# One vector add over two PSUM banks instead of two, in the middle down units of a Strassen-Winograd FFN

### What is the reference?

```python
def _ffn_half(x, g, w_gu, w_down):
    h = _rmsnorm(x, g)
    gate, up = jnp.split(h @ w_gu, 2, axis=-1)
    return (jax.nn.silu(gate) * up) @ w_down
...
        for i in range(DEPTH):                       # DEPTH = 2, D_MODEL = 1024, D_FF = 4096
            x = x + 0.5 * _ffn_half(x, norm_g[i, 0], ffn_w_gate_up[i, 0], ffn_w_down[i, 0])
            h = _rmsnorm(x, norm_g[i, 1])
            ...                                      # an SSM mixer in layer 0, a convolution in layer 1
            x = x + m.astype(x.dtype)
            x = x + 0.5 * _ffn_half(x, norm_g[i, 2], ffn_w_gate_up[i, 1], ffn_w_down[i, 1])
        y = _rmsnorm(x, final_norm_g)
```

### What was edited?

The table that lists VectorE's adds of a down unit has, for a mid unit, one entry for P6 and one for P7, each over both banks (544 columns), in place of two entries each over one bank (272 columns). The order of the adds among one another, and that of the products, stays.

```diff
 WADD = {"first": (("P2", 0, 2), ("P6", 0, 1), ("P6", 1, 1), ("P5", 0, 1), ("P5", 1, 1), ("P7", 0, 2), ("P3", 0, 2)),
-        "mid": (("P5", 0, 2), ("P2", 0, 2), ("P6", 0, 1), ("P6", 1, 1), ("P3", 0, 2), ("P7", 0, 1), ("P7", 1, 1)),
+        "mid": (("P5", 0, 2), ("P2", 0, 2), ("P6", 0, 2), ("P3", 0, 2), ("P7", 0, 2)),
         "final": (("P5", 0, 2), ("P6", 0, 1), ("P6", 1, 1), ("P2", 0, 2), ("P7", 0, 1), ("P7", 1, 1), ("P3", 0, 2))}
```

### Where does the old version spend its time?

The page is one execution under the profiler, slowest core; times in us unless marked ns, Lnnn a source line. Parts: engine busy times, 40 slices in busy tenths (PEclk is TensorE's granted clock), DMA queues, the critical chain, the costliest instruction groups (busy, mean ns, idle before and its releaser), DMA issues.

```text
span 3159.9 us, 72869 instructions; the slowest of 8 cores (3157.8 to 3159.9 us)
## 1 busy us (share of the span) xinstructions
PE 3087.3 (98%) x23476; PEld 2251.7 (71%) x23476; DVE 2393.5 (76%) x5323; ACT 1071.0 (34%) x2295; POOL 375.1 (12%) x496
## 2 busy tenths in 40 slices
PE   8999999999999999999999999999999999999998
PEld 5666666666666666787788787878666787878875
DVE  7677767766677757788888888888767688888865
ACT  4222322232322322434344434443311244344325
POOL 0002210002300002000000000000221000000002
PEclk9999999999999999999999999999999999999999
DMA  8754676665476744444444444444344444444444
GB/s 184 161 93 91 113 152 133 119 110 107 84 147 120 132 83 76 75 82 77 78 81 82 74 81 76 83 79 76 67 75 73 76 81 77 79 77 84 82 76 147
DMA packets 197083, 303.56 MB, mean 96 GB/s; under 512 B 97520, under 2 KB 134000, under 8 KB 196720
## 3 DMA queue, kind: packets, MB, share of 16 engines
q0 software_dynamic: 62640, 227.08, 43.8%
q1 hardware_dynamic: 132448, 69.58, 8.8%
q10 hardware_dynamic: 1632, 2.23, 0.3%
HBM read 497.92 MB, written 30.06 MB: 167 GB/s over the span
## 4 chain that ended last, share of the span: by engine, by line
PE 91%; DVE 4%; issue 2%; ACT 1%; POOL 1%; DMA 1%; DVEq 0%; SPq 0%; ACTq 0%; POOLq 0%
PE ps L1075 43%; PE ps L1047 33%; PE ps L1357 11%; PE ps L1502 2%; POOL sb_rstd L947 1%; DVE ps L2049 1%; DVE sb_x L2139 1%; DMA sb_x<-xT 1%; DVE sb_hidw L2053 1%; DVE sb_sum L2104 1%; PE ps L1446 0%; ACT sb_wu L1605 0%; PE ps L1327 0%; PE ps L1459 0%; PE ps L1423 0%
## 5 line engine op out<-in xcount | busy, mean ns | idle before, releaser
L1047 PE MATMUL ps<-sb_xnh,sb_wh 128*128 128x408 f16 (+1 forms) x4944 | 779.8, 318 | 0.3 <-ACT sb_tmp L1751 0.3
L1047 PEld LDWEIGHTS ps<-sb_xnh,sb_wh 128*128 128x128 f16 x4944 | 478.4, 98 | 274.1 <-issue 3.7
L1075 PE MATMUL ps<-sb_T,sb_sum 128*128 128x272 f16 x3648 | 472.1, 279 | 20.0 <-ACT sb_wu L1605 17.9
L923 POOL DMA_DIRECT2D sb_wh<-wpc x331 | 175.7, 531 | 2249.9 <-PE ps L1075 1387.6
L1075 PEld LDWEIGHTS ps<-sb_T,sb_sum 128*128 128x128 f16 x3648 | 354.1, 98 | 94.5 <-issue 29.7
L1991 DVE TENSOR_TENSOR sb_hid<-ps,sb_tmp 128x408 bf16<-128x408 f32 (+1 forms) x312 | 165.7, 534 | 318.0 <-PE ps L1047 229.6
L1751 ACT ACTIVATE sb_tmp<-ps 128x408 f32<-128x408 f32 (+1 forms) x312 | 144.9, 472 | 749.3 <-PE ps L1047 739.5
L1357 PE MATMUL ps<-sb_hid,sb_wbf 128*128 128x408 bf16 (+1 forms) x2400 | 374.2, 317 | 2.9 <-DVE sb_x L2001 2.7
L2139 DVE SCALAR_TENSOR_TENSOR sb_x<-ps,sb_x 128x272 f32<-128x272 f32 (+1 forms) x608 | 323.8, 577 | 56.1 <-PE ps L1075 49.2
L1628 ACT ACTIVATE ps<-ps 128x272 f32<-128x272 f32 x456 | 172.7, 382 | 536.2 <-PE ps L1075 419.0
L1075 PE MATMUL ps<-sb_xnh,sb_wh 128*128 128x272 f16 x2432 | 332.2, 279 | 1.7 <-ACT sb_wsg L1609 1.7
(11 more groups left out here) (245 smaller groups left out, 3705.1 us busy)
## 6 DMA issues: line engine op xcount, KB each, us to landing
sb_wh<-wpc POOLq DMA_DIRECT2D x331, 512.0 KB, 6.1
sb_wbf<-wpc POOLq DMA_DIRECT2D x98, 512.0 KB, 7.0
sb_cs<-w_cs SPq DMA_DIRECT2D x20, 408.0 KB, 6.5
sb_x<-xT SPq DMA_DIRECT2D x8, 544.0 KB, 15.0
w_xs<-sb_xn SPq DMA_DIRECT2D x16, 272.0 KB, 6.6
sb_U<-w_xs SPq DMA_DIRECT2D x128, 34.0 KB, 4.1
sb_xn<-w_ys SPq DMA_DIRECT2D x128, 34.0 KB, 5.7
yT<-sb_x SPq DMA_DIRECT2D x8, 544.0 KB, 2.8
```

The source lines that it names most:

```text
L923: G.dma_start(out=dst[p % NWBF][:, :], in_=self.d_wpc[self.piece_src[p]]).then_inc(self.ld_w[p % NWBF], 16)
L1047: mm = T.matmul(self.bank(g)[:, 0:nsz], w[:, k, :], xn[:, h, k, n0:n0 + nsz], start=(k == 0), stop=(k == KT - 1))
L1075: mm = T.matmul(self.ps[:, base + b, 0:WN], lhs[:, k, :], rhs[k], start=(nm in ("P1", "P5") and k == 0), stop=(k == 3), skip_group_check=True)
```

### How fast was the old version?

| what | value |
|---|---|
| device time, median of 3 runs | 3160.36 us (3159.43 to 3160.77) |
| profiled execution, its time / span of the slowest core | 3161.09 us / 3159.9 us |
| granted TensorE clock, mean of each core | 0.997 to 0.998 |
| PE busy | 3087.3 us (98%) |
| DVE busy | 2393.5 us (76%) |
| ACT busy | 1071.0 us (34%) |
| chain that ended last | PE 91%, DVE 4%, issue 2% |
| L1075 (the Strassen products), share of that chain | 43% |
| L1189 (norm statistics matmul) | 12 matmuls, median 433 ns |

### Did it help?

The kernel now needs 0.83% more time.

The changed kernel took 3189.34 us (median of 4 runs, 3188.56 to 3189.68), the kernel before 3160.51 us (4 runs): a ratio of 1.0083, 95% interval 1.0052 to 1.0114, 28.8 us slower. Some executions, whatever the kernel, are 7 to 18% longer, at a granted clock of 0.81 to 0.94 on one die instead of 0.997, and every median, difference and ratio in this document leaves them out.

The account below looks back on a forecast made before the run. TensorE was taken to bound the kernel: 94 waits of 0.28 us make 26 us, with 1 to 2 us of remnants 3160.4 + 28 = 3188 us, range 3178 to 3200.

Parts of the forecast that it names:

- What VectorE saves: VectorE's adds: one add of both banks 0.72 us against two in 0.78, about 8 us over 110 pairs, off the path.
- The start, the length and the release: P6's whole add: starts 1.26 us after P6's first matmul, takes 0.72, and P7's load follows 0.12 us after its end.
- The alternative of 0.22 us for the release: From add's end to the next product's load: 0.22 us instead of 0.12, making the loss 36 us.
- The strongest objection: TensorE's modelled ends: banks released some 0.3 us sooner than read, time stays at 3160 us; within 0.2% had chance 0.05.
- 94 full waits of 0.28 us: TensorE before P7 and P4: of 110 waits, 94 lose 0.28 us each, 26 us in sum.
- remnants: 1 to 2 us added to the full waits; the statistics matmul covers nearly all of P6's waits in 12 units.
- products follow each other with no gap: TensorE before the change: a product every 0.925 us without pause, P6 at 1673.80 and P7 at 1675.65.

### Why was the prediction right?

The forecast was 3188 us in a range of 3178 to 3200, and slower with a chance of 0.93; the measured time is 3189.34 us against 3160.51, which is 28.8 us more where 28 was forecast.

**The main cause.** TensorE bounds this stretch, and it writes P6, P7 and P4 into the same two PSUM banks, with one other product (0.925 us) between each two. Before it may write again, VectorE must have read the last sum. With one add over both banks, the read cannot begin before the second bank is complete and then takes 0.72 us, so TensorE pauses before P7 and before P4: P7 follows 2.13 us behind P6 and P4 2.14 us behind P7, instead of 1.85, and a unit takes 7.04 us instead of 6.48. With P6's add alone made whole the kernel lost 14.6 us, with P7's alone 14.9 us. With the two short adds kept, and TensorE made to wait for the second of them, it lost 5.5 us: most of the loss is in how late the one long add ends.

**What VectorE saves is worth nothing.** The prediction said that one add of 0.72 us in place of two in 0.78 saves about 8 us off the path. The adds to x did take 7.6 us less (334.6 us before, 327.0 after), but the engine's busy time did not fall (2393.5 us of 3160 before, 2396.0 of 3189 after), its idle time ahead of the adds grew, and the kernel gained nothing by it. The Trainium skill, in Perfetto Trace Analysis, section Optimizing Scalar/DVE Operations, says that larger operations help where the engine is saturated, and that where it is not but makes other engines pause, breaking instructions up may let work complete sooner. The traces agree: VectorE is busy 76% of the span before the change, and the kernel with the short adds is 28.8 us faster.

**The start, the length and the release.** The prediction put P6's add 1.26 us behind P6's first matmul, gave it 0.72 us, and put the next load 0.12 us after its end; the 0.12 came from a single place in the trace before, where TensorE did wait. In the kernel after, the add starts at 1674.36, 1.26 us behind 1673.10, and the load at 1675.20, 0.12 us behind the add's end. The alternative of 0.22 us for the release, which would have made 36 us, did not occur. The Trainium skill, in Perfetto Trace Analysis, section Optimization Strategy, says to find the gaps of the limiting engine and the instruction whose semaphore ends them. Here that is the long add, which ends 0.12 us ahead of P7's load after the change, behind a gap of 0.39 us; before the change there was no gap there, and the short add that P7's first bank waits for ended some 0.34 us ahead of the load.

**The strongest objection.** TensorE's recorded ends are modelled, so the banks might have been released 0.3 us sooner than read, and the time stayed at 3160 us. It did not happen. The sum rested on the starts of VectorE's adds. Before the change P2's add, which is whole in both kernels, started at 1674.13, 1.26 us behind P2's first matmul:

```profile
1672.87 1.09 PE L1075 MATMUL ps<-sb_hidw,sb_wh 128*128 128x272 f16 x8
```

After the change P6's whole add started the same 1.26 us behind P6.

**The count.** 94 full waits of 0.28 us and 1 to 2 us of remnants were forecast; the table of waits has 97 more pauses before product loads. By the first matmuls of all 55 mid units in the two traces, P7 stands 13.3 us later behind P6 in sum, and P4 15.6 us later behind P7; the two make up the 28.8 us. The 12 units with a statistics matmul have 1.4 us of the first (2.14 us from P6 to P7 instead of 1.98 to 2.05), as the remnants said. That products follow each other with no gap was not so everywhere: in six mid units, two at the end of each of three chunks, P7 stood 2.22 to 2.31 us behind P6 before the change already, and 2.49 after, which is nearly the same loss.

One term was left out: in 5 of the 55 units of every core P7's add starts some 0.36 us late. Timeline of such a unit in the kernel after (P7, its add, the load of P4):

```profile
1682.28 1.09 PE L1075 MATMUL ps<-sb_hT,sb_sum 128*128 128x272 f16 x8
...
1683.89 0.72 DVE L2139 SCALAR_TENSOR_TENSOR sb_x<-ps,sb_x 128x544 f32<-128x544 f32 x1 [0.83 <-PE ps L1075]
...
1684.73 0.82 PEld L1075 LDWEIGHTS ps<-sb_hT,sb_wh 128*128 128x128 f16 x8 [0.74 <-issue]
```

The add starts 1.61 us behind P7 instead of 1.26 or 1.27, and TensorE pauses 0.74 us instead of 0.38. Five of these make 1.8 us of P4's 15.6. The forecast of 28 us came out 0.8 us short, less than this term alone: the other terms were a little too large, so the number was met somewhat better than its parts.

**What was ruled out.** That a whole add costs by itself, by its load on VectorE or in PSUM: with the same whole adds but P6 computed one product earlier, the pause before P7 was gone, and the kernel was 20.2 us slower than the kernel before instead of 28.8. That the loss is in waiting for both banks as such: with two short adds and TensorE waiting for the second the kernel took 3165.4 us, only 5.5 us more than before.

### What carries over to other kernels?

Where a limiting engine waits for another engine's read of the buffers that it writes next, compare that read's start, length and release with the work that lies in between. Here 1.26 us to the read's start, 0.72 us of read and 0.12 us to the release, 2.10 us together, stood against 1.74 us from a product's first matmul to the time when the load of the product after the next was due. Of two short reads the first starts sooner, and the last ends sooner (1.76 us against 1.98), though they take more time in sum. 110 instructions fewer on an engine that has idle time gained nothing here. To move a product away from the next one into the same banks gives room to that pair alone: look at which pair it comes near to instead. With P6 ahead of P2 the wait before P7 went, but a statistics matmul that needs P2's add waited 0.39 us in 12 units.

### What did the runs show of the hardware that was not expected?

A stalled weight load is followed by its matmul after 0.03 us (1675.20 and 1675.23), one that runs ahead after 0.11 (1675.54 and 1675.65 before the change), so with a pause of 0.39 us shown ahead of it, and a load that comes 0.36 us later than before, TensorE loses 0.28 us.

The late adds stand at the same five units on all 8 cores, 48 units apart within a run of chunks, and in the kernel with P7's add alone made whole none of P4's waits was long in this way. It is 1.8 us of the 28.8. The traces show where they lie: at fixed places in VectorE's stream of instructions. Count all VectorE instructions of the trace from 0, its semaphore instructions included. The five adds are numbers 4923, 6331, 7739, 9788 and 11196, each 59 or 60 above a multiple of 128. In this trace the instruction behind a semaphore instruction starts 0.05 us after it on the median, but 0.40 us after it where its number is 59 above a multiple of 128 (57 places); the other five kernels' traces show the same 0.40 us at 59. The places move with the number of instructions ahead of them: in the kernel before, two adds of mid units start late at such places, and neither holds TensorE up by more than 0.06 us, and in the kernel with P7's add alone made whole no add that P4 waits for is at one. What VectorE does at these places is open: no run was made for it.
